# Feed-forward up-projections: two wide passes and a sum of halves against three passes of 256 columns, with the turned tokens moved by 96 bytes

## The chip, the core and the metric

The kernel runs on one core of one Trainium2 chip. The metric is the device time of one execution in microseconds (us); lower is better. The core has five engines that run side by side and meet through semaphores: TensorE (PE in the profile, its weight loads PEld), VectorE (DVE), ScalarE (ACT), GpSimd (POOL) and SyncE (SP), which here only starts transfers. On-chip data lies in SBUF (224 KiB in each of 128 partitions), and TensorE writes its results to eight PSUM banks of 512 fp32 columns each.

## The reference

256 tokens of width 1024 go through a first block (a hybrid mixer and a mixture of 32 experts) and then through two layers of a second block. What matters here is the feed-forward of the second block, which occurs four times (twice per layer), with d_ff = 2816 = 22 x 128:

```python
def swiglu(h, w1, w3, w2):
    return (jax.nn.silu(h @ w1) * (h @ w3)) @ w2

for l in range(DEPTH_2):                                   # 2
    x = x + 0.5 * swiglu(rmsnorm_2(x, ffn1_norm[l]), ffn1_w1[l], ffn1_w3[l], ffn1_w2[l])
    ... # hgrn2 and pooling mixer
    ... # attention over 256 memory tokens
    x = x + 0.5 * swiglu(rmsnorm_2(x, ffn2_norm[l]), ffn2_w1[l], ffn2_w3[l], ffn2_w2[l])
```

## The kernel before

**Split numbers.** Every dense product is made of fp32r matmuls on values split in two: `hi` is the value rounded to fp32r, `lo` is what is left. A product is hi x hi + hi x lo + lo x hi, all summed in PSUM. Weights come by SyncE's transfers of 1 MB into a ring of 8 slots; each transfer holds two chunks of 128 x 1024. ScalarE rounds a chunk to `chunk_hi` (L1145), VectorE makes `chunk_lo` (L1553), into 5 chunk buffers; `round_ahead` and `rest_ahead` do so up to 5 chunks ahead of use. TensorE waits for `chunk_lo` of a chunk and releases its buffer with `chunk_used`.

**Normed tokens.** Ahead of each stage TensorE turns the residual (L602) into PSUM, ScalarE writes the rounded, gained value to `normed_T` hi (L1172), and VectorE the remainder to `normed_T` lo (L1596). `normed_T` is one tensor of 2 x 8 x 256 fp32r elements per partition (`beside`, 16384 bytes), so that `both` can address hi and lo of one k as 2 x 256 columns. All tensors ahead of it in SBUF have sizes that are multiples of 128 bytes. The factor of the norm (one number per token) is worked out meanwhile; `spread` multiplies a diagonal with ones on TensorE (L614) to get it as a row, `take_row` copies it to SBUF (L1589), and it is multiplied in behind the product.

**The feed-forward (`ffn`).** For each of 22 column tiles f: two up tiles (j = 0 from w1, j = 1 from w3; each 8 steps of k, weights stationary, tokens moving), and then `down(f - 1)` with 12 matmuls of 512 columns (`hidden_split` stationary, the chunk of w2 moving; L536 to L538). An up tile is made by `wide_features`: in each k a high pass (L557) with `w.hi` and 512 moving columns (hi and lo of the tokens beside each other) into the two halves of a PSUM bank, and a low pass (L561) with `w.lo` and the 256 hi columns into the first half. So a bank holds a sum in two halves, and one f needs two banks of the four `loose` banks: two f are in flight, and f waits for `up_added` of f - 2. The other stages (mixer, hgrn, cross attention) use `features` instead: in each k three matmuls of 256 columns (`three`, L536 to L538) into half a bank.

VectorE's part of one f (L2032 to L2039): it adds the halves of both banks (`tensor_reduce`, L2032), waits for that, multiplies by the norm's row (L2034, `up_scaled`), waits for ScalarE's silu (L1384), multiplies it with the other part (L2036), waits for ScalarE's rounding into `hidden_split.hi` (L1388), and writes `hidden_split.lo` (L2038). `down(f)` waits for that.

**Order by hand.** All queues are written out by hand. In `ffn`, `spread` stands behind the tile f = 1, j = 0; then comes the tile f = 1, j = 1, a wait for `rms_row`, and `down(0)`. At the end come `down(20)` and `down(21)` behind the two tiles of f = 21.

**Others that touch `normed_T`.** The experts' stage keeps its one-hot matrices in it (`hot_of`), as moving operand of the gathers; `tokens` uses it as stationary operand; the memory tokens of the cross attention are turned into it too (`mem_T`).

Of the kernel before, what the change touches and what calls it, by code (L numbers as in the profile page):

```python
# [11 lines left out]
ALU = mybir.AluOpType  # L12
ACT = mybir.ActivationFunctionType
AX = mybir.AxisListType

P = 128
T = 256
TT = T // P
D = 1024
DT = D // P  # L20
# [39 lines left out]
CHUNKS = 5  # L60
# [211 lines left out]
def up_chunk(base, f, j):  # L272
    return base + j if f == 0 else base + 3 * f - 1 + j


def down_chunk(base, f):
    return base + min(3 * f + 4, 3 * (D_FF // P) - 1)
# [26 lines left out]
def tiles(x):  # L304
    return x.rearrange("p (a b) -> p a b", b=T)
# [19 lines left out]
def build(nc, a, out):  # L325
    with ExitStack() as ctx:
        def sb(name, *shape):
            return ctx.enter_context(nc.sbuf_tensor(name, list(shape), F32))

        def split(name, *shape):  # L330
            return Split(*(ctx.enter_context(nc.sbuf_tensor(f"{name}_{part}", list(shape), F32R))
                           for part in ("hi", "lo")))

        def beside(name):

            x = ctx.enter_context(nc.sbuf_tensor(name, [P, 2, DT, T], F32R))
            return Split(x[:, 0, :, :], x[:, 1, :, :], x[:, :, :, :].rearrange("p s k t -> p k s t"))
# [9 lines left out]
        chunks = [Split(*(nc.alloc_sbuf_tensor_at(f"chunk_{i}_{part}", [P, CHUNK], F32R,  # L347
                                                  offset=arena_at + ((RING + i) * 2 + j) * CHUNK * 4)
                          for j, part in enumerate(("hi", "lo"))))[:, :] for i in range(CHUNKS)]
        normed = beside("normed_T")  # L350
        mix_T = split("mix_T", P, DT, T)
        q_T = sb("q_T", P, DT, T)
        k_T = sb("k_T", P, DT, T)
# [30 lines left out]
        loose_banks = ctx.enter_context(nc.psum_tensor("loose_banks", [P, 4 * 512], F32))  # L384
        loose = [loose_banks[:, 512 * i:512 * (i + 1)] for i in range(4)]
# [23 lines left out]
        M, W = S.mark, S.at  # L409
# [25 lines left out]
        row, mem_row, mix_row = attn[:, 2, 0:T], attn[:, 2, T:2 * T], scratch[1][:, 512:512 + T]  # L435
# [7 lines left out]
        def on_pair(x):  # L443
            return x.unsqueeze(1).broadcast_to([P, 2, T])
# [89 lines left out]
        def tensor_program(e):  # L534
            def three(out_ap, lhs, rhs, first, last):
                e.matmul(out_ap, lhs.hi, rhs.hi, start=first, stop=False)  # L536
                e.matmul(out_ap, lhs.hi, rhs.lo, start=False, stop=False)  # L537
                return e.matmul(out_ap, lhs.lo, rhs.hi, start=False, stop=last)  # L538

            def features(n, out_ap, src, key=None):  # L540
                chunk = chunks[n % CHUNKS]
                w = Split(*(x.rearrange("p (t n) -> p t n", t=DT) for x in (chunk.hi, chunk.lo)))
                e.wait_ge(*W("chunk_lo", n))
                for k in range(DT):
                    if key and k % 2 == 0:
                        e.wait_ge(*W("normed_lo", key, k // 2))
                    last = three(out_ap, w[:, k, :], src[:, k, :], k == 0, k == DT - 1)
                last.then_inc(*M("chunk_used", n))

            def wide_features(n, bank, src, key=None):  # L550

                chunk = chunks[n % CHUNKS]
                w = Split(*(x.rearrange("p (t n) -> p t n", t=DT) for x in (chunk.hi, chunk.lo)))
                halves = tiles(bank)

                def high(k):
                    return e.matmul(halves, w.hi[:, k, :], src.both[:, k, :, :], start=(k == 0), stop=(k == DT - 1),  # L557
                                    skip_group_check=True)

                def low(k):  # L560
                    return e.matmul(halves[:, 0, :], w.lo[:, k, :], src.hi[:, k, :], start=False, stop=False,  # L561
                                    skip_group_check=True)

                e.wait_ge(*W("chunk_lo", n))
                for k in range(DT):
                    if key and k % 2 == 0:
                        e.wait_ge(*W("normed_lo", key, k // 2))
                    last = [step(k) for step in ((high, low) if k == 0 else (low, high))][-1]
                last.then_inc(*M("chunk_used", n))

            def tokens(n, outs, src, pair):
# [35 lines left out]
            def norm(r):  # L607
                turn(r, resid, DT, lambda t: residual(r, t))

            def spread(r, diagonal):  # L610

                e.wait_ge(*W("diagonal", r))
                for t in range(TT):
                    last = e.matmul(row_bank(r)[:, t * P:(t + 1) * P], ones, diagonal[:, t * P:(t + 1) * P], start=True,  # L614
                                    stop=True)
                last.then_inc(*M("rms_spread", r))
# [54 lines left out]
            def mixer():  # L671
# [17 lines left out]
                for j in range(2):  # L689
                    features(n + 2 + j, y_banks[3][:, j * T:(j + 1) * T], normed)  # L690
# [289 lines left out]
            def ffn(r):  # L980
                n0, n_f = base[r], D_FF // P
                norm(r)

                def down(f):
                    n = down_chunk(n0, f)
                    e.wait_ge(*W("hidden_lo", r, f))
                    e.wait_ge(*W("chunk_lo", n))
                    for t in range(TT):
                        for half in range(2):
                            last = three(y_banks[2 * t + half][:, :], hidden_split[:, f % 2, t * P:(t + 1) * P],  # L990
                                         chunks[n % CHUNKS][:, half * 512:(half + 1) * 512], f == 0, f == n_f - 1)
                        if f == n_f - 1 and t == 0:
                            last.then_inc(*M("half_fed", r))
                    last.then_inc(*M("chunk_used", n))

                for f in range(n_f):
                    if f > 1:
                        e.wait_ge(*W("up_added", r, f - 2))
                    for j in range(2):
                        wide_features(up_chunk(n0, f, j), loose[f % 2 * 2 + j], normed, r if f == j == 0 else None)  # L1000
                        if f == 1 and j == 0:
                            spread(r, scratch[3] if r == "ffn1_0" else gain_row)
                    if f == 1:
                        e.wait_ge(*W("rms_row", r))
                    if f:
                        down(f - 1)
                down(n_f - 1)
# [536 lines left out]
        def vector_program(e):  # L1544
# [56 lines left out]
            def norm(r, dst, gain):  # L1601
                turned_lo("normed_lo", r, dst, gain, DT)
                inverse_rms(r)
# [412 lines left out]
            def ffn(r, gain):  # L2016
                n0, n_f = base[r], D_FF // P
                if r == "ffn1_0":
                    joint_norm(r)
                else:  # L2020
                    norm(r, normed, gain)
                    diagonals(r, gain_row)
                for f in range(n_f):
                    for j in range(2):
                        rest_ahead(up_chunk(n0, f, j))
                    if f == 0:
                        take_row(r)
                    s, h = silus[:, f % 4 * T:(f % 4 + 1) * T], hidden[:, f % 4 * T:(f % 4 + 1) * T]
                    up = scaled_up[f % 2][:, 0:2 * T]
                    e.wait_ge(*W("chunk_used", up_chunk(n0, f, 1)))  # L2030
                    parts = loose_banks[:, f % 2 * 1024:(f % 2 + 1) * 1024].rearrange("p (j s t) -> p j t s", s=2, t=T)
                    e.tensor_reduce(tiles(up), parts, AX.X, ALU.add).then_inc(*M("up_added", r, f))  # L2032
                    e.wait_ge(*W("up_added", r, f))
                    e.tensor_tensor(tiles(up), tiles(up), on_pair(row), ALU.mult).then_inc(*M("up_scaled", r, f))  # L2034
                    e.wait_ge(*W("silu", r, f))
                    e.tensor_tensor(h, s, up[:, T:2 * T], ALU.mult).then_inc(*M("hidden", r, f))  # L2036
                    e.wait_ge(*W("hidden_hi", r, f))
                    e.tensor_tensor(hidden_split.lo[:, f % 2, :], h, hidden_split.hi[:, f % 2, :].bitcast(F32),  # L2038
                                    ALU.subtract).then_inc(*M("hidden_lo", r, f))  # L2039
                    if f:  # L2040
                        rest_ahead(down_chunk(n0, f - 1))
                add_outputs("fed", (r,), (W("half_fed", r), W("chunk_used", down_chunk(n0, n_f - 1))), 0.5)
# [314 lines left out]
```

## Time and profile before

| | us |
|---|---|
| Median of 3 runs (1959.36 to 1960.78) | 1959.76 |
| The profiled execution | 1957.88 |
| Its span in the profile | 1956.0 |
| Time around the span (1957.88 - 1956.0) | 1.88 |
| PE busy | 1786.6 (91%) |
| DVE busy | 1080.1 (55%) |
| ACT busy | 764.9 (39%) |

The page of the profile cuts the span into 40 slices. Its row `PEclk` shows the clock granted to TensorE in tenths of full speed (9 is 90% or more), full speed being 2.4 GHz and the level below it 1.2 GHz. The stages in order are: the first mixer (0 to about 185 us), the router and the experts (to about 690), feed-forward 1 of layer 0 (695 to 883), hgrn and cross attention of layer 0 (885 to 1128), feed-forward 2 of layer 0 (1130 to 1318), feed-forward 1 of layer 1 (1321 to 1508), hgrn and cross attention of layer 1, and feed-forward 2 of layer 1 (1757 to 1944).

A matmul's duration in the trace overlaps with the one behind it. How long a pass holds TensorE is therefore read from the distance between the starts of neighbouring passes, called the pitch below.

### The profile page before, as it was taken

What the parts mean: (1) busy time and instruction counts of PE and PEld (TensorE: products, weight loads), DVE (VectorE), ACT (ScalarE), POOL (GpSimd) and SP (SyncE); (2) the same over time, 40 slices, a digit from 0 to 9 for tenths busy, and PEclk for the clock granted to TensorE, in tenths of its full rate; (3) what the DMA queues carried; (4) which work ended last, traced back from release to release, by engine and by line L of the source; (5) the groups of instructions that cost most, each with busy time, mean ns of one, the idle gap of its engine ahead of it and who ended that gap; (6) DMA issues with size and microseconds to landing.
All of it is one profiled execution on the core that took longest, in us unless ns stands there. A gap on an engine that the chain in (4) does not pass through costs nothing.

```text
span 1956.0 us, 23596 instructions
## 1 busy us (share of the span) xinstructions
PE 1786.6 (91%) x9558; PEld 1360.3 (70%) x9558; DVE 1080.1 (55%) x1468; ACT 764.9 (39%) x1121; POOL 38.1 (2%) x32
## 2 busy tenths in 40 slices
PE   7988799889898889998889999999999798989997
PEld 6856444343343378888779778888888778978886
DVE  5654311111110177777865477777777785547775
ACT  6444211101010154446445454445445644554443
POOL 0000000000000000000300000000000020000000
PEclk9977799999999989999999999999999899999999
DMA  9414399999999965563345246554555434525540
GB/s 337 143 43 151 156 421 421 421 421 421 421 421 421 408 225 194 194 210 126 123 143 179 87 163 194 186 187 153 194 194 173 155 93 166 173 87 171 190 156 33
DMA packets 194976, 428.16 MB, mean 219 GB/s; under 512 B 9888, under 2 KB 136112, under 8 KB 170288
## 3 DMA queue, kind: packets, MB, share of 16 engines
q1 hardware_dynamic: 192976, 422.92, 59.4%
q10 hardware_dynamic: 1888, 3.67, 0.6%
q8 instruction: 79, 1.29, 0.3%
q14 instruction: 33, 0.27, 0.0%
HBM read 425.52 MB, written 1.05 MB: 218 GB/s over the span
## 4 chain that ended last, share of the span: by engine, by line
PE 71%; DMA 13%; DVE 9%; ACT 4%; issue 3%; DVEq 0%; ACTq 0%; SPq 0%
PE loose_banks L557 17%; DMA arena<-in_expert_w 13%; PE loose_banks L561 8%; PE bank L536 8%; PE bank L537 7%; PE bank L538 7%; PE loose_banks L865 6%; DVE chunk_lo L1553 2%; PE loose_banks L536 2%; PE loose_banks L538 2%; PE loose_banks L537 2%; PE loose_banks L902 2%; PE loose_banks L602 1%; ACT chunk_hi L1145 1%; PE loose_banks L842 1%
## 5 line engine op out<-in xcount | busy, mean ns | idle before, releaser
L1553 DVE TENSOR_TENSOR chunk_lo<-arena,chunk_hi 128x1024 fp32r<-128x1024 f32 x416 | 509.6, 1253 | 163.0 <-ACT chunk_hi L1145 160.4
L557 PE MATMUL loose_banks<-normed_T,chunk_hi 128*128 128x512 f32 x1408 | 495.3, 396 | 4.6 <-DVE normed_T L1596 4.6
L1145 ACT ACTIVATE chunk_hi<-arena 128x1024 fp32r<-128x1024 f32 x416 | 424.3, 1051 | 136.7 <-PE bank L538 70.4
L561 PE MATMUL loose_banks<-normed_T,chunk_lo 128*128 128x256 f32 x1408 | 364.6, 279 | 0.0
L557 PEld LDWEIGHTS loose_banks<-normed_T,chunk_hi 128*128 128x128 f32 x1408 | 257.9, 188 | 55.9 <-issue 5.6
L561 PEld LDWEIGHTS loose_banks<-normed_T,chunk_lo 128*128 128x128 f32 x1408 | 265.3, 188 | 15.9
L536 PE MATMUL bank<-chunk_hi,mix_T_hi 128*128 128x512 f32 x512 | 203.0, 396 | 12.5 <-issue 7.0
L537 PE MATMUL bank<-chunk_lo,mix_T_hi 128*128 128x512 f32 x512 | 200.4, 391 | 0.0
L538 PE MATMUL bank<-chunk_hi,mix_T_lo 128*128 128x512 f32 x512 | 200.2, 391 | 0.0
L1384 ACT ACTIVATE scratch<-scratch 128x256 f32<-128x256 f32 x88 | 36.8, 418 | 322.0 <-DVE scratch L2034 322.0
L1968 DVE TENSOR_TENSOR scratch<-scratch,loose_banks 128x512 f32<-128x512 f32 x16 | 11.0, 689 | 228.3 <-issue 214.1
L865 PE MATMUL loose_banks<-arena,v_tok 128*64 128x512 f32 x512 | 116.3, 594 | 21.8 <-DMA arena<-in_expert_w 21.8
L865 PE MATMUL loose_banks<-arena,q_T 128*64 128x512 f32 x512 | 116.4, 594 | 11.8 <-DMA arena<-in_expert_w 10.3
L902 PE MATMUL loose_banks<-arena,scratch 128*64 128x512 f32 x512 | 113.4, 595 | 10.8 <-issue 10.8
L2032 DVE TENSOR_REDUCE scratch<-loose_banks 128x512 f32<-128x1024 f32 x88 | 107.6, 1223 | 27.6 <-PE loose_banks L557 27.3
L536 PEld LDWEIGHTS bank<-chunk_hi,mix_T_hi 128*128 128x128 f32 x512 | 97.0, 189 | 33.5 <-issue 8.7
L538 PEld LDWEIGHTS bank<-chunk_hi,mix_T_lo 128*128 128x128 f32 x512 | 96.8, 189 | 20.9
L537 PEld LDWEIGHTS bank<-chunk_lo,mix_T_hi 128*128 128x128 f32 x512 | 96.9, 189 | 20.1
L865 PEld LDWEIGHTS loose_banks<-arena,v_tok 128*64 128x64 f32 x512 | 40.5, 137 | 94.7 <-issue 94.7
L865 PEld LDWEIGHTS loose_banks<-arena,q_T 128*64 128x64 f32 x512 | 40.5, 137 | 84.2 <-issue 65.7
L536 PE MATMUL loose_banks<-normed_T,chunk_hi 128*128 128x256 f32 x320 | 91.3, 285 | 2.6 <-DVE normed_T L1596 2.6
L902 PEld LDWEIGHTS loose_banks<-arena,scratch 128*64 128x64 f32 x512 | 41.0, 137 | 72.6 <-issue 72.6
(330 smaller groups left out, 2418.3 us busy)
## 6 DMA issues: line engine op xcount, KB each, us to landing
arena<-in_expert_w SPq DMA_DIRECT2D x192, 1024.0 KB, 24.1
arena<-in_ffn_w SPq DMA_DIRECT2D x132, 1024.0 KB, 5.3
arena<-in_w_in SPq DMA_DIRECT2D x32, 1024.0 KB, 6.9
arena<-in_xa_wkv SPq DMA_DIRECT2D x16, 1024.0 KB, 5.3
arena<-in_w_out SPq DMA_DIRECT2D x12, 1024.0 KB, 5.7
arena<-in_xa_wq SPq DMA_DIRECT2D x8, 1024.0 KB, 5.0
arena<-in_xa_wo SPq DMA_DIRECT2D x8, 1024.0 KB, 5.0
k_T<-in_mem ACTq DMA_DIRECT2D x2, 1024.0 KB, 4.9
```

What stands on the lines that cost most here:

```text
L536: e.matmul(out_ap, lhs.hi, rhs.hi, start=first, stop=False)
L537: e.matmul(out_ap, lhs.hi, rhs.lo, start=False, stop=False)
L538: return e.matmul(out_ap, lhs.lo, rhs.hi, start=False, stop=last)
L557: return e.matmul(halves, w.hi[:, k, :], src.both[:, k, :, :], start=(k == 0), stop=(k == DT - 1), skip_group_check=True)
L561: return e.matmul(halves[:, 0, :], w.lo[:, k, :], src.hi[:, k, :], start=False, stop=False, skip_group_check=True)
L602: last = e.transpose(loose[k // 2][:, k % 2 * T + t * P:k % 2 * T + (t + 1) * P], src[:, t, k * P:(k + 1) * P], ident)
L865: last = e.matmul(bank[i * SLOTS:(i + 1) * SLOTS, :], x_T[k][:, at + i * SLOTS:at + (i + 1) * SLOTS], expert_tile(pair, i, matrix, k), sta ...
L902: last = e.matmul(down_bank(pair, column)[i * SLOTS:(i + 1) * SLOTS, :], hidden_T[:, at:at + SLOTS], expert_tile(pair, i, 2, j)[:, column ...
L1145: e.activation(chunk_part(c, chunks[c % CHUNKS].hi), chunk_source(c), ACT.Copy).then_inc(*M("chunk_hi", c))
L1384: e.activation(s, scaled_up[f % 2][:, 0:T], ACT.Silu).then_inc(*M("silu", r, f))
L1553: e.tensor_tensor(lo, chunk_source(c), hi.bitcast(F32), ALU.subtract).then_inc(*M("chunk_lo", c))
L2032: e.tensor_reduce(tiles(up), parts, AX.X, ALU.add).then_inc(*M("up_added", r, f))
```

## The change

The tile's two passes (512 and 256 columns) become the three of 256 columns that the other stages use; each tile then fills half a bank, so one `loose` bank holds both tiles of one f, and four f are in flight. VectorE's sum of halves goes, and its multiplication by the row reads PSUM. The wait of TensorE ahead of a tile's bank is for `up_scaled` of f - 4. `normed_T` gets 96 bytes ahead of it and 32 bytes behind it, so that it alone starts 96 bytes behind a multiple of 128; all tensors behind it keep their place within 128 bytes.

```diff
+        sb("off_by_96_bytes", P, 24)
         normed = beside("normed_T")
+        sb("back_by_32_bytes", P, 8)
...
-            def wide_features(n, bank, src, key=None):
-
-                chunk = chunks[n % CHUNKS]
-                w = Split(*(x.rearrange("p (t n) -> p t n", t=DT) for x in (chunk.hi, chunk.lo)))
-                halves = tiles(bank)
-
-                def high(k):
-                    return e.matmul(halves, w.hi[:, k, :], src.both[:, k, :, :], start=(k == 0), stop=(k == DT - 1),
-                                    skip_group_check=True)
-
-                def low(k):
-                    return e.matmul(halves[:, 0, :], w.lo[:, k, :], src.hi[:, k, :], start=False, stop=False,
-                                    skip_group_check=True)
-
-                e.wait_ge(*W("chunk_lo", n))
-                for k in range(DT):
-                    if key and k % 2 == 0:
-                        e.wait_ge(*W("normed_lo", key, k // 2))
-                    last = [step(k) for step in ((high, low) if k == 0 else (low, high))][-1]
...
                 for f in range(n_f):
-                    if f > 1:
-                        e.wait_ge(*W("up_added", r, f - 2))
+                    if f > 3:
+                        e.wait_ge(*W("up_scaled", r, f - 4))
                     for j in range(2):
-                        wide_features(up_chunk(n0, f, j), loose[f % 2 * 2 + j], normed, r if f == j == 0 else None)
+                        features(up_chunk(n0, f, j), loose[f % 4][:, j * T:(j + 1) * T], normed,
+                                 r if f == j == 0 else None)
...
                     up = scaled_up[f % 2][:, 0:2 * T]
                     e.wait_ge(*W("chunk_used", up_chunk(n0, f, 1)))
-                    parts = loose_banks[:, f % 2 * 1024:(f % 2 + 1) * 1024].rearrange("p (j s t) -> p j t s", s=2, t=T)
-                    e.tensor_reduce(tiles(up), parts, AX.X, ALU.add).then_inc(*M("up_added", r, f))
-                    e.wait_ge(*W("up_added", r, f))
-                    e.tensor_tensor(tiles(up), tiles(up), on_pair(row), ALU.mult).then_inc(*M("up_scaled", r, f))
+                    e.tensor_tensor(tiles(up), tiles(loose[f % 4]), on_pair(row), ALU.mult).then_inc(
+                        *M("up_scaled", r, f))
```

## Rows read from the trace of the kernel before

**Rows 1.** The page, chain that ended last: shares of the span by line

```profile
PE loose_banks L557 17%; DMA arena<-in_expert_w 13%; PE loose_banks L561 8%; PE bank L536 8%; PE bank L537 7%; PE bank L538 7%; PE loose_banks L865 6%; DVE chunk_lo L1553 2%; PE loose_banks L536 2%; PE loose_banks L538 2%; PE loose_banks L537 2%; PE loose_banks L902 2%; PE loose_banks L602 1%; ACT chunk_hi L1145 1%; PE loose_banks L842 1%
```

**Rows 2.** Stretches: length, busy PE, PEld, DVE, ACT, POOL (x), clock, DMA share, GB/s

```profile
205.00:691.00 486.00, 429.21 (x1966) 191.74 (x1966) 70.48 (x110) 58.38 (x123) 0.00 (x0) 0.98 0.97 400
...
1130.00:1318.00 188.00, 184.92 (x977) 157.57 (x978) 144.44 (x169) 88.77 (x121) 0.00 (x0) 1.00 0.56 180
```

**Rows 3.** PE's groups by shape: times, busy us, mean ns, idle before

```profile
L557 PE MATMUL loose_banks<-normed_T,chunk_hi 128*128 128x512 f32 x1408 | 495.3, 396 | 4.6 <-DVE normed_T L1596 4.6
...
L536 PE MATMUL loose_banks<-normed_T,chunk_hi 128*128 128x256 f32 x320 | 91.3, 285 | 2.6 <-DVE normed_T L1596 2.6
```

**Rows 4.** Timeline of PE (start us, us), a feed-forward: tile j=1, down, j=0

```profile
1159.05 0.27 PE L561 MATMUL loose_banks<-normed_T,chunk_lo 128*128 128x256 f32 x1
...
1159.74 0.27 PE L561 MATMUL loose_banks<-normed_T,chunk_lo 128*128 128x256 f32 x1
1159.85 0.40 PE L557 MATMUL loose_banks<-normed_T,chunk_hi 128*128 128x512 f32 x1
...
1160.78 0.39 PE L536 MATMUL bank<-chunk_hi,mix_T_hi 128*128 128x512 f32 x1
...
1163.50 0.39 PE L557 MATMUL loose_banks<-normed_T,chunk_hi 128*128 128x512 f32 x1
...
1163.96 0.40 PE L557 MATMUL loose_banks<-normed_T,chunk_hi 128*128 128x512 f32 x1
...
1166.08 0.63 PE L557 MATMUL loose_banks<-normed_T,chunk_hi 128*128 128x512 f32 x2
```

**Rows 5.** Timeline of PE, three-pass tiles over memory tokens: 17 pitches

```profile
1019.91 0.28 PE L538 MATMUL loose_banks<-normed_T,chunk_lo 128*128 128x256 f32 x1
...
1021.95 0.28 PE L537 MATMUL loose_banks<-normed_T,chunk_hi 128*128 128x256 f32 x1
```

**Rows 6.** Timeline of PE, three-pass tiles early on: 10 pitches

```profile
15.70 0.41 PE L537 MATMUL bank<-normed_T,chunk_hi 128*128 128x256 f32 x1
...
17.84 0.41 PE L538 MATMUL bank<-normed_T,chunk_lo 128*128 128x256 f32 x1
```

**Rows 7.** Timeline of PE: plain fp32, 16 turnings of 128 columns in a row

```profile
1036.45 1.97 PE L602 MATMUL loose_banks<-constants,resid 128*128 128x128 f32 x16 [0.78 <-DVE k_T L2137]
```

**Rows 8.** Timeline, start of a feed-forward: from the row to down(0)

```profile
1139.71 0.42 DVE L1589 COPY attn<-bank 128x256 f32<-128x256 f32 x1 [1.71 <-PE bank L614]
...
1140.16 1.22 DVE L2032 TENSOR_REDUCE scratch<-loose_banks 128x512 f32<-128x1024 f32 x1
...
1141.42 0.69 DVE L2034 TENSOR_TENSOR scratch<-scratch,attn 128x512 f32<-128x512 f32 x1
...
1144.04 0.47 PE L536 MATMUL bank<-chunk_hi,mix_T_hi 128*128 128x512 f32 x1 [1.54 <-issue]
```

**Rows 9.** Timeline, end of a feed-forward: down(20), the last sum, down(21)

```profile
1310.42 0.39 PE L536 MATMUL bank<-chunk_hi,mix_T_hi 128*128 128x512 f32 x1
...
1310.62 1.22 DVE L2032 TENSOR_REDUCE scratch<-loose_banks 128x512 f32<-128x1024 f32 x1 [0.40 <-PE loose_banks L557]
...
1314.44 0.50 PE L536 MATMUL bank<-chunk_hi,mix_T_hi 128*128 128x512 f32 x1 [1.14 <-DVE mix_T_lo L2038]
```

**Rows 10.** Line L2137: times, duration ns min/median/max, first and last start, shapes

```profile
L2137 DVE TENSOR_TENSOR k_T<-loose_banks,attn x8: 691/692/693, 1018.9 to 1664.5; 128x512 f32<-128x512 f32 x8
```

**Rows 11.** PE's waits: us in total, times, longest

```profile
PE loose_banks L631 <- DVE mix_T_lo L2104: 11.4, 2, 7.2
...
PE bank L536 <- issue: 7.0, 4, 2.4
...
PE bank L536 <- DVE mix_T_lo L2038: 4.5, 4, 1.1
```

More of the change, by code:

```diff
@@ L547, in features @@
                     last = three(out_ap, w[:, k, :], src[:, k, :], k == 0, k == DT - 1)
-                last.then_inc(*M("chunk_used", n))
-            def wide_features(n, bank, src, key=None):
-                chunk = chunks[n % CHUNKS]
-                w = Split(*(x.rearrange("p (t n) -> p t n", t=DT) for x in (chunk.hi, chunk.lo)))
-                halves = tiles(bank)
-                def high(k):
-                    return e.matmul(halves, w.hi[:, k, :], src.both[:, k, :, :], start=(k == 0), stop=(k == DT - 1),
-                                    skip_group_check=True)
-                def low(k):
-                    return e.matmul(halves[:, 0, :], w.lo[:, k, :], src.hi[:, k, :], start=False, stop=False,
-                                    skip_group_check=True)
-                e.wait_ge(*W("chunk_lo", n))
-                for k in range(DT):
-                    if key and k % 2 == 0:
-                        e.wait_ge(*W("normed_lo", key, k // 2))
-                    last = [step(k) for step in ((high, low) if k == 0 else (low, high))][-1]
                 last.then_inc(*M("chunk_used", n))
```

## The prediction

> **What bounds the kernel now.** I read the page's chain first: the work that ended last is TensorE's own for most of the span, and the two passes that the change replaces, L557 and L561, carry 25% of it [rows 1]. Then the stretches: in one whole feed-forward PE is busy 184.9 of 188.0 us at a granted clock of 1.00, the full 2.4 GHz; DVE is busy 144.4, ACT 88.8, and the transfers move 180 GB/s, where the experts' stretch reaches 400 [rows 2]. So a feed-forward is bound by how fast TensorE takes its passes, and DVE, ACT and DMA have slack. The groups give the counts: 1408 high passes, as many low ones, and 320 groups of three passes elsewhere with the same moving tensor [rows 3]. 1408 = 4 feed-forwards x 44 tiles x 8 steps of k. Last I read pitches, since durations overlap, and the two places where a feed-forward's TensorE stands still.
>
> **The pitch now.** A j = 1 tile takes five steps of k from 1159.05 to 1160.78, that is 0.346 us a step; a j = 0 tile six steps from 1163.96 to 1166.08, 0.353 us [rows 4]. The mean is 0.350. The 768 columns of a step need 0.320 at 2.4 GHz, so 0.030 is lost over two passes, 0.015 each. The twelve passes of 512 columns of a down take 2.72 us (1160.78 to 1163.50), 0.2267 each, of which the columns need 0.2133: again 0.013 lost [rows 4]. The three-pass tiles: 17 pitches in 2.04 us, 0.120 each, of which 0.1067 are columns: 0.013 lost [rows 5]. So the loss goes by the pass and its weight load, not by the column. At the lower clock it is gone: ten pitches take 2.14 us, 0.214, and 256 columns at 1.2 GHz need 0.2133 [rows 6].
>
> **Two passes become three.** The columns stay (512 + 256 = 3 x 256). At today's pitch a step costs 3 x 0.120 = 0.360 in place of 0.350: +0.010. Not all steps count. The first tile of a stage is paced by DVE's making of `normed_T`, and the tile f = 1, j = 1 lies beside the DVE chain that runs from the row to down(0) [rows 8]. 42 of 44 tiles are left: 4 x 42 x 8 = 1344 steps, +13.4 us.
>
> **The sum of halves goes.** 88 sums of 1.22 us and a step of 0.04 to the next (1140.16 to 1141.42: 1.26) leave DVE. The multiplication behind it then reads PSUM in place of SBUF; the same form from PSUM takes 0.692 at L2137 [rows 10], the one from SBUF 0.69 [rows 8], so that costs nothing. In the middle of a stage all of this lies beside TensorE's work and is worth nothing. It counts at two places. At the start, down(0) waits for the chain from the copy of the row at 1139.71 to 1144.04, in which PE stands 1.54 us [rows 8]; the four such waits are 7.0 us [rows 11]. The chain gets 1.26 shorter, less than each of these waits, so it is worth all of it: 4 x 1.26 = -5.0. At the end, down(20) from 1310.42 covers 2.73 us of the chain from the last tile to down(21) at 1314.44, and PE stands 1.14 [rows 9], 4.5 us in four stages [rows 11]. With 1.26 less the chain is as long as the cover: -4.5. What is late next is down(20) itself. Together -9.5.
>
> **Four in flight.** The wait for `up_added` of f - 2 has no row among PE's waits: the sum of f - 2 is over long before the tile of f starts. Its successor (`up_scaled` of f - 4) lies a further 16 us back. Nothing won, nothing lost. A faster TensorE asks for chunks sooner: at 8.1 us per f, 1.5 MB are 190 GB/s, and ACT and DVE would be busy some 4 and 5 of 8.1 us. No new bound.
>
> **The 96 bytes.** No row shows a moving operand of an fp32r pass at another place within 128 bytes, so I bound the effect. Now weights and tokens both start at a multiple of 128 in every pass. The loss of 0.013 could be the two reads (tokens of this pass, weights of the next) getting in each other's way, or a fixed cost of changing weights. For the first speaks that it goes with the weight load, that it is absent at half the column rate [rows 6], that it moves with the phase (0.346 against 0.353 for the same operands, banks apart), and that a low pass of 256 columns can be followed after 0.11 (1159.74 to 1159.85) while a weight load runs beside it [rows 4]. Against it: the high pass behind then takes the more, so that the mean stays at 0.013 in the fast tiles. The bounds of the pitch: below, 256 columns at 2.4 GHz, 0.1067. Above, the slow tile: it loses 0.0165 a pass (0.353 - 0.320, halved) where the fast one loses 0.013; I let the offset cost the same 0.0033 on top, 0.1233. The plain fp32 turnings, which load 128 weights per 128 columns, have a pitch of 0.113 ((1.97 - 0.27) / 15, 0.27 being one turning's own length) [rows 7]: weights alone can be taken that fast. I take 0.112, next to both this and the 0.11 of the low pass. A step is then 0.336: 1344 x (0.336 - 0.350) = -18.8 us instead of +13.4.
>
> The 960 passes of hgrn and memory tiles have the same moving tensor, without a change in their code: 960 x 0.008 = 7.7 us at most. In hgrn TensorE afterwards waits for DVE anyway (11.4 us in two stages [rows 11]), which swallows a part; I take -5.0. Where the turned tokens are stationary or the transfers set the time (experts: DMA share 0.97 [rows 2]) I count nothing.
>
> On this the Trainium skill, "TensorE: Matmul & The Clock Gate", has two rules. In "Step-by-step: what each phase is for" it says that TensorE has two independent SBUF read ports and that loading the next weights doesn't steal read bandwidth from the running matmul. By this rule the offset gives nothing and the time is that of rival A below; the trace neither shows nor excludes it. "Back-to-back issue gap" gives N / 2.4 + 2.5 ns, an estimate of 109 ns for 256 columns and 216 for 512; the rows here show 120 and 227, so the trace disagrees for fp32r at these addresses. A pitch of 109 would make the time about 1911 us by the same sum.
>
> **The sum.** -18.8 - 9.5 - 5.0 = -33.3 against the profiled execution of 1957.9 (span 1956.0, 1.9 around it): 1924.6. The median stands 1.9 above the profiled execution: 1926.5.
>
> **Rivals.**
> A, the offset does nothing (a fixed cost per weight change). +13.4 - 9.5 = +3.9: 1963.7. For it: the mean loss of 0.013 at three widths and patterns, the same to a nanosecond [rows 4, 5]. This is where the gain off the path is eaten by one more pass per step.
> B, the offset makes the reads collide more: 1024 bytes from 96 touch nine groups of 128 bytes instead of eight. The place is each of the 1344 steps, the price 3 x 0.0033 on top of the +0.010: 1344 x 0.020 = +26.9, the other tiles 960 x 0.0033 = +3.2, less 9.5: +20.6, 1980. It turns to slower from a pitch of 0.119 on (1344 x (3p - 0.350) + 960 (p - 0.120) = 9.5 gives p = 0.1189).
> C, the offset lifts nearly all of the loss, pitch 0.109: 1344 x -0.023 = -30.9, 960 x -0.011 = -10.6 of which 8 on the path, -9.5: 1911.
> D, the change's sum of halves isn't on the path at all (the stalls are of another cause, as "issue" hints): then 9.5 is missing from any of these. The lengths of the DVE chain fit the stalls to 0.1 us, so this gets little.
>
> **How the numbers follow.** Offset helps (my forecast and C, pitch below 0.118): 0.60, of which the forecast's neighbourhood 0.35 and C 0.25. A: 0.27. B: 0.13. What a measurement here can tell from no change is about 0.2%, 3.9 us; A lies right at that bound (taking 0.350 a little high or low moves it across), so I give 0.17 of it to "same" and 0.10 to "slower". Faster 0.60, same 0.17, slower 0.23. The range goes from just under C, 1908, to 1975, most of the way to B.
>
> **What would show each step.** PE's groups: L557 and L561 gone, L536 to L538 with 1408 + 320 passes each into `loose_banks`. The timeline in a feed-forward: the pitch of 256-column passes, 0.112 or 0.120 or above; the same for the memory tiles, whose code is unchanged, so that they show the offset by itself. L2032 gone, DVE's busy time down by 108 us. "L536 <- issue" down from 7.0 to 2.0, and the wait for L2038 near nothing. The distance from one f to the next, now 16 x 0.350 + 2.72 = 8.3, at 8.1. The prediction is wrong if the offset changes the pitch of passes where the turned tokens are stationary, or of the downs, which touch no byte of them, or if the pitch depends on a phase that neither tile shows now.

## The result, and the profile after

The changed kernel takes 1969.68 us in the median of five runs (1966.84 to 1971.83), the kernel before 1959.36 in the same five: a ratio of 1.0048, with a 95% interval of 1.0034 to 1.0062. It is slower by 10.3 us, where the forecast was 1926.5. The profiled execution took 1971.83, at a span of 1970.0; that is the slowest of the five, 14.0 above the span of before.

The page of the kernel after: busy PE, PEld, DVE, ACT, POOL with their instructions, then PE's largest groups, which answer to [rows 3].

```profile
PE 1812.9 (92%) x10966; PEld 1440.3 (73%) x10966; DVE 974.2 (49%) x1380; ACT 766.3 (39%) x1121; POOL 38.2 (2%) x32
...
L538 PE MATMUL loose_banks<-normed_T,chunk_hi 128*128 128x256 f32 x1728 | 488.0, 282 | 7.5 <-DVE normed_T L1578 7.5
L540 PE MATMUL loose_banks<-normed_T,chunk_lo 128*128 128x256 f32 x1728 | 488.2, 283 | 0.0
L539 PE MATMUL loose_banks<-normed_T,chunk_hi 128*128 128x256 f32 x1728 | 486.4, 281 | 0.0
...
L538 PE MATMUL bank<-chunk_hi,mix_T_hi 128*128 128x512 f32 x512 | 205.3, 401 | 2.6 <-issue 1.7 <-DVE mix_T_lo L1771 0.9
```

The change did what it says: 1408 + 320 groups of three passes, DVE 105.9 us less busy, and the four waits named "issue" ahead of down(0) down from 7.0 to 1.7 us [rows 11]. The wait for L2038 ahead of down(21) has no row any more. The stretch of [rows 2], cut at the same times; in this trace feed-forward 2 of layer 0 starts at 1135.2, so the first 5 us belong to the stage ahead:

```profile
1130.00:1318.00 188.00, 186.49 (x1322) 174.79 (x1321) 115.26 (x143) 88.84 (x122) 0.00 (x0) 1.00 0.56 183
```

The timeline of PE in it, a down, two tiles, the next down, as [rows 4]:

```profile
1164.86 0.39 PE L538 MATMUL bank<-chunk_hi,mix_T_hi 128*128 128x512 f32 x1
...
1167.65 0.28 PE L538 MATMUL loose_banks<-normed_T,chunk_hi 128*128 128x256 f32 x1
...
1173.39 0.39 PE L538 MATMUL bank<-chunk_hi,mix_T_hi 128*128 128x512 f32 x1
```

The 48 passes of 256 take 5.74 us, 0.1196 each: what three passes took elsewhere before [rows 5]; the offset brought nothing. And the 12 passes of the down, which the change doesn't touch, take 2.79 us where they took 2.72 [rows 4]: 0.2325 each in place of 0.2267. All passes of 512 columns with a chunk moving are slower like this, in the first mixer too: over the whole trace those with mix_T as weights went from 227 to 232 ns, those with normed_T as weights from 228 to 234 (means of the pitches at the full clock).

The two places where TensorE stood still, timeline of the kernel after, as [rows 8] and [rows 9]:

```profile
1144.64 0.43 DVE L1571 COPY attn<-bank 128x256 f32<-128x256 f32 x1 [1.87 <-PE bank L595]
...
1145.10 0.69 DVE L2013 TENSOR_TENSOR scratch<-loose_banks,attn 128x512 f32<-128x512 f32 x1
...
1147.71 0.47 PE L538 MATMUL bank<-chunk_hi,mix_T_hi 128*128 128x512 f32 x1 [0.23 <-issue]
...
1318.46 0.39 PE L538 MATMUL bank<-chunk_hi,mix_T_hi 128*128 128x512 f32 x1
...
1321.25 0.48 PE L538 MATMUL bank<-chunk_hi,mix_T_hi 128*128 128x512 f32 x1
```

From the copy of the row to down(0) it is 3.07 us, before 4.33; from down(20) to down(21) 2.79 without a wait, before 4.02.

### The profile page after: what moved, and what is told of

Same layout as the page of the kernel before. It is cut to its first block, busy times and chain, and to the rows that moved or that the text cites. A ratio compares the mean times of both kernels' runs of the same rounds, so it can differ in the third digit from the quotient of the medians.

```text
span 1970.0 us, 26316 instructions
## 1 busy us (share of the span) xinstructions
PE 1812.9 (92%) x10966; PEld 1440.3 (73%) x10966; DVE 974.2 (49%) x1380; ACT 766.3 (39%) x1121; POOL 38.2 (2%) x32
## 4 chain that ended last, share of the span: by engine, by line
PE 72%; DMA 13%; DVE 8%; ACT 3%; issue 3%; DVEq 0%; ACTq 0%; SPq 0%
DMA arena<-in_expert_w 13%; PE loose_banks L538 11%; PE loose_banks L540 11%; PE loose_banks L539 11%; PE bank L538 8%; PE bank L540 8%; PE bank L539 8%; PE loose_banks L846 6%; DVE chunk_lo L1535 2%; PE loose_banks L883 2%; PE loose_banks L583 1%; ACT chunk_hi L1127 1%; PE loose_banks L823 1%; PE loose_banks L612 1%; PE loose_banks L825 1%
## 5 line engine op out<-in xcount | busy, mean ns | idle before, releaser
L538 PE MATMUL loose_banks<-normed_T,chunk_hi 128*128 128x256 f32 x1728 | 488.0, 282 | 7.5 <-DVE normed_T L1578 7.5
L540 PE MATMUL loose_banks<-normed_T,chunk_lo 128*128 128x256 f32 x1728 | 488.2, 283 | 0.0
L539 PE MATMUL loose_banks<-normed_T,chunk_hi 128*128 128x256 f32 x1728 | 486.4, 281 | 0.0
L538 PEld LDWEIGHTS loose_banks<-normed_T,chunk_hi 128*128 128x128 f32 x1728 | 326.1, 189 | 12.5 <-issue 8.7
L539 PEld LDWEIGHTS loose_banks<-normed_T,chunk_hi 128*128 128x128 f32 x1728 | 326.1, 189 | 3.5
L540 PEld LDWEIGHTS loose_banks<-normed_T,chunk_lo 128*128 128x128 f32 x1728 | 323.7, 187 | 0.0
```

## The experiments

**The two reads at chosen addresses (m1_offsets).** A kernel of its own: 48 passes per line, weights of 128 x 128, the moving operand 8192 bytes behind them plus a displacement; both in one array `room` of 4-byte elements.

```python
            # L60, displacement 0:   room[:, 0:128] and room[:, 2048:2304]; L61: 32 bytes; L63: 96; L64: 128
            last = run(lambda i: e.matmul(banks[i % 2][:, 0:256], room[:, 0:128], room[:, 2048:2304], start=True, stop=True), 48)
            # L73 to L85: the same displacements with 512 columns (L77: 128 bytes, L81: 256); L98: both 96 bytes on
```

> A bench: back-to-back fp32r passes with 128 x 128 weights, 48 per case, over one rounded copy of x; the output is left empty of any computation (x is copied out). Cases: 256 and 512 moving columns, the moving operand 8192 bytes behind the weights plus 0, 32, 64, 96, 128, 160, 192, 224, 256, 384, 512, 1024, 2048; then the weights displaced instead, then both displaced alike. Theory 'relative place' (the two reads get in each other's way by their distance): 120 and 227 ns at distance 0, other values at some offsets, 233 at 128 for 512 columns, and both displaced alike is as at 0. Theory 'absolute place' (each read alone pays for where it starts): both displaced alike differs from 0 as much as one displaced. Theory 'fixed cost of a weight change': 120 and 227 ns in all cases.

Its timeline (start us, us, line, times). A case's pitch is the distance to the next case's start by 48.

```profile
24.59 5.92 PE L60 MATMUL bank<-room 128*128 128x256 f32 x48
30.36 5.82 PE L61 MATMUL bank<-room 128*128 128x256 f32 x48
36.01 5.82 PE L62 MATMUL bank<-room 128*128 128x256 f32 x48
41.67 5.91 PE L63 MATMUL bank<-room 128*128 128x256 f32 x48
47.42 5.86 PE L64 MATMUL bank<-room 128*128 128x256 f32 x48
...
98.87 11.07 PE L73 MATMUL bank<-room 128*128 128x512 f32 x48
109.78 11.37 PE L74 MATMUL bank<-room 128*128 128x512 f32 x48
...
143.19 11.36 PE L77 MATMUL bank<-room 128*128 128x512 f32 x48
154.39 11.40 PE L78 MATMUL bank<-room 128*128 128x512 f32 x48
...
188.01 11.05 PE L81 MATMUL bank<-room 128*128 128x512 f32 x48
198.90 11.36 PE L82 MATMUL bank<-room 128*128 128x512 f32 x48
...
338.14 11.08 PE L98 MATMUL bank<-room 128*128 128x512 f32 x48
349.06 11.07 PE L99 MATMUL bank<-room 128*128 128x512 f32 x48
```

256 columns: 120.2 ns at displacement 0 (5.77 us by 48), 117.7 at 32 bytes, 119.8 at 96, the very value that the change chose. 512 columns: 227.3 at 0, 233.3 at 128 (L77), and again 226.9 at 256 (L81) and 233.1 at 384 (L82); at 512, 1024 and 2048 it was 227 too. With both operands 96 bytes on (L98) it is 227.5, as at 0. So the distance between the two operands counts, modulo 256 bytes, not where either lies: "relative place". That the two reads get in each other's way, as the theory says, fits this; m1 shows the dependence on the distance and not its cause. The unit of 128 bytes, by which the change keeps the rest in place, isn't the one that counts.

**The parts of the change (e1, e2, e3, e5).** e1 takes both paddings out of the changed kernel. e2 puts only them into the kernel before. e3 moves only what lies behind `normed_T`:

```diff
         normed = beside("normed_T")
+        sb("off_by_128_bytes", P, 32)
```

e5 is the changed kernel with `sb("back_by_160_bytes", P, 40)` in place of the 32 bytes behind.

> The changed kernel without the two paddings: three passes and four tiles in flight only. Theory 'relative place': the passes of 512 columns come back from 232 to 234 ns to 227 to 228, the passes of 256 stay at 120, and the time is that of rival A, 1963 us (before plus 3.9). Theory 'neighbours' (a three-pass tile leaves TensorE in a phase that costs the downs): the downs stay at 232 and the time at 1969.

> The kernel before with the two paddings only (normed_T at 96 bytes behind a multiple of 128, everything behind it 128 bytes further). Theory 'relative place': 512-column passes at 232 to 234 ns, 1536 + 528 of them by some 5.5 ns = +11 us less what is hidden, so 1966 to 1971 us if the wide tiles keep their 350 ns a step. Theory 'neighbours': 227 ns and about 1959 to 1960 us.

> The kernel before with 128 bytes behind normed_T and nothing ahead of it: normed_T stays, mix_T and all behind it move by 128 bytes. Theory 'relative place': only the passes with mix_T as weights (1536) go from 227 to 232, those with normed_T as weights (528) and the wide tiles stay; +5 x 1536 = +7.7 us at most, about 1966. If the offset of 96 is what matters, nothing changes: 1959 to 1960.

> The changed kernel with 160 bytes behind normed_T in place of 32, so that normed_T stays 96 bytes behind a multiple of 256 but all else lies at the distance of before. Theory 'distance modulo 256': the downs are back at 229 (as with three passes alone), passes with normed_T as weights stay at 234 (528 x 6 = +3.2 us, less what is hidden), the 256-column passes at 120: 1963.1 + 1 to 3 = 1964 to 1966. If only the 96 bytes cost anything, this is as slow as the changed kernel, 1969.7.

| | median us | to before, 95% interval | a down of 12 passes |
|---|---|---|---|
| changed kernel | 1969.68 | 1.0048 (1.0034 to 1.0062) | 2.79 |
| e1: three passes alone | 1963.08 | 1.0013 (1.0004 to 1.0023) | 2.74 |
| e2: paddings alone | 1965.93 | 1.0036 (1.0022 to 1.0049) | 2.79 |
| e3: all behind normed_T by 128 | 1965.16 | 1.0030 (1.0020 to 1.0039) | 2.80 |
| e5: three passes, 96 and 160 | 1968.17 | 1.0049 (1.0035 to 1.0063) | 2.76 |

The timeline of a down and what follows it, in e1:

```profile
1167.85 0.40 PE L536 MATMUL bank<-chunk_hi,mix_T_hi 128*128 128x512 f32 x1
...
1170.59 0.28 PE L536 MATMUL loose_banks<-normed_T,chunk_hi 128*128 128x256 f32 x1
```

The same in e3:

```profile
1161.30 0.40 PE L537 MATMUL bank<-chunk_hi,mix_T_hi 128*128 128x512 f32 x1
...
1164.10 0.39 PE L558 MATMUL loose_banks<-normed_T,chunk_hi 128*128 128x512 f32 x1
```

Three passes alone give what was said of rival A, 1963; the tiles at 120. Against the kernel before in the same round (1959.98) that is +3.1 us, and the paddings alone (e2) are +6.0, at the lower edge of the 1966 to 1971 that was expected, with the downs at 2.79 as in the changed kernel. The two parts add up to 9.1 of its 10.3. The 128 bytes behind `normed_T` alone cost 5 us, with no three passes anywhere: in e3 a down takes 0.233 us a pass, while passes with normed_T as weights, which e3 leaves in place, stay at 228 ns. The theory "neighbours" has a small part: after a three-pass tile a down begins slower, 229 ns on average in e1 against 227, some 2 us in all. e5 is a miss in time: 1968.2 (1965.6 to 1972.1) where 1964 to 1966 was expected, no different from the changed kernel. Its trace shows the expected pitches, downs at 230 ns, normed_T as weights at 234, tiles at 120. But with the downs 0.02 us shorter than in the changed kernel (2.76 against 2.78 on average), the two tiles behind are 0.01 longer (5.76 against 5.75), so that one f takes 8.53 us in both. Its four feed-forwards take 754.9 us together, against 755.7 in the changed kernel and 753.0 in e1. And its six times fall in two groups, 1965.6 to 1966.3 (the profiled one is of these) and 1970.0 to 1972.1; what makes the second wasn't found. So how the cost of the paddings divides between the two kinds of 512-column passes stays open: e3 gives 5.2 us to those with mix_T as weights, by the medians of e5 and the changed kernel it is at most 1.5.

**The sum of halves (e4).** The kernel before, without padding, with three passes and a direct multiplication at the first and last f alone:

```diff
-                        wide_features(up_chunk(n0, f, j), loose[f % 2 * 2 + j], normed, r if f == j == 0 else None)
+                        bank, key = loose[f % 2 * 2 + j], r if f == j == 0 else None
+                        if f in (0, n_f - 1):
+                            features(up_chunk(n0, f, j), bank[:, 0:T], normed, key)
+                        else:
+                            wide_features(up_chunk(n0, f, j), bank, normed, key)
...
+                    if f in (0, n_f - 1):
+                        e.tensor_tensor(tiles(up), parts[:, :, :, 0], on_pair(row), ALU.mult).then_inc(
+                            *M("up_scaled", r, f))
...
```

The other f keep the sum and the multiplication of before, and the tile of f = 2 waits for `up_scaled` of f = 0, which has no sum to wait for.

> The kernel before (no padding, wide tiles and sums) but for the first and the last f of each feed-forward, which are made with three passes and multiplied straight from PSUM. If the sum of halves costs 9.5 us at the two ends and nothing between, this gives the 9.5 us for 96 steps at +10 ns (+1.0): 1951.3 us, with the two waits ahead of down(0) and down(21) at 2.0 and 0 us. If the stalls are of another cause (rival D), nothing: 1960 to 1961.

1947.83 us, ratio 0.9943 (0.9931 to 0.9956): 3.5 us faster than expected. PE's waits:

```profile
PE bank L536 <- issue: 1.9, 4, 1.1
```

Before it was 7.0 us [rows 11]; the wait for L2038 is gone, and from down(20) to down(21) it is 2.77 us in all four. In the trace the first three feed-forwards are each 2.3 us shorter than before (190.1, 188.1 and 188.5 from one stage's start to the next against 192.4, 190.4 and 190.8), 9.2 for four. The median shows 12. The feed-forwards account for 9 of these and the remaining 3 aren't explained: outside the feed-forwards the code is the same, and there the two profiled executions differ stage by stage in both directions (the first mixer 1.9 us shorter, hgrn and cross attention 2.4 shorter in layer 0 and 2.8 longer in layer 1).

**The kernel's patterns (m2_patterns).** Distances within the arrays and steps of k as in the kernel. L66 to L80: three passes with the tokens displaced by 0, 32, ... 224 bytes; L82 to L96: low and high pass; L98 to L112: tokens as weights. 16 steps each.

> A bench with the kernel's own patterns and distances within its arrays (chunk hi and lo 4096 bytes apart, token hi and lo 8192 apart, steps of k of 512 and 1024 bytes), 16 steps per case, tokens displaced by 0, 32, 64, 96, 128, 160, 192, 224 bytes; nothing of the reference is computed, x is copied out. Patterns: three passes of 256 with tokens moving, low pass of 256 plus high pass of 512 with tokens moving, 512 columns of a chunk moving with tokens as weights. Theory 'distance modulo 256': at 0 the three patterns take 360, 350 and 227 ns a step or pass as in the kernel; at 96 three passes gain nothing (120.0 each, as in the first bench), at 64 they take 3 x 117.8 = 353; tokens as weights take 233 or 234 at every distance but 0. Rival: the step of k blurs all of it and the patterns take the same at all displacements.

```profile
27.34 5.92 PE L66 MATMUL bank<-room 128*128 128x256 f32 x48
33.10 5.82 PE L68 MATMUL bank<-room 128*128 128x256 f32 x48
...
61.56 5.82 PE L78 MATMUL bank<-room 128*128 128x256 f32 x48
67.21 5.84 PE L80 MATMUL bank<-room 128*128 128x256 f32 x48
...
72.89 5.82 PE L82 MATMUL bank<-room 128*128 128x256 f32 x32
78.54 5.71 PE L84 MATMUL bank<-room 128*128 128x256 f32 x32
84.09 5.82 PE L86 MATMUL bank<-room 128*128 128x256 f32 x32
...
140.12 3.84 PE L110 MATMUL bank<-room 128*128 128x512 f32 x16
143.80 3.89 PE L112 MATMUL bank<-room 128*128 128x512 f32 x16
```

A step of three passes takes 360 ns at 0 (5.76 by 16), 353 at 192 (L78) and, in the lines left out, 359 to 360 at 96. A wide step takes 353 at 0 and 347 at 32 (L84). Tokens as weights take 229 to 230 at 192 (L110) and 232 to 234 at 32 to 160, so 233 or 234 "at every distance but 0" was wrong for 192. There the weights lie 192 bytes on, so that the moving operand is 64 bytes on modulo 256, where m1 has 229 too.

**The right distance in the kernel (e6, e7).** e6 is the changed kernel with `normed_T` 192 bytes behind a multiple of 256, and 64 bytes behind it, so that all else is in its old place. e7 is e4 with 32 and 224 bytes.

> The changed kernel with normed_T 192 bytes behind a multiple of 256 (64 bytes behind it, so that all else is where it was). By the benches (distance modulo 256) at 192 three passes take 353.4 ns a step in place of 360, and passes with tokens as weights 229.2 in place of 226.7. So the feed-forwards gain 1344 x 6.6 ns = 8.9 us on three passes alone (1963.1), the hgrn and memory tiles 1 to 2, and tokens as weights cost 528 x 2.5 ns = 1.3: 1953 to 1956 us. If the bench's pattern doesn't carry over to the kernel (other chunks' distances, other engines at work, the phase after a down), it stays at 1963 to 1966.

> The first and last f in three passes, the others wide (the fastest so far, 1947.8), and normed_T 32 bytes behind a multiple of 256 with 224 bytes behind it. By the bench a wide step takes 346.7 ns at 32 in place of 350 to 353, three passes 353.4, passes with tokens as weights 233.5 in place of 227. Gain 1280 x 3.3 = 4.2 in the wide tiles, 1 to 2 in the hgrn and memory tiles, loss 528 x 6.5 = 3.4: about 1945 us, within 2 of the one without. If only the distance 0 is good for a kernel as a whole, it is slower than 1947.8.

e6: 1948.66, ratio 0.9943 (0.9930 to 0.9957), some 5 us better than expected. e7: 1948.47, ratio 0.9943 (0.9929 to 0.9957), where 1945 was expected, and not different from e4: the middle of a feed-forward, from f = 2 to down(20), took 163.4 us against 163.7 in e4, so the bench's gain of a wide step didn't carry over, and passes with tokens as weights rose to 233 ns. In e6 the tiles of the feed-forward behave as in the bench (timeline of PE):

```profile
1161.92 0.39 PE L538 MATMUL bank<-chunk_hi,mix_T_hi 128*128 128x512 f32 x1
...
1164.64 0.28 PE L538 MATMUL loose_banks<-normed_T,chunk_hi 128*128 128x256 f32 x1
...
1170.30 0.39 PE L538 MATMUL bank<-chunk_hi,mix_T_hi 128*128 128x512 f32 x1
```

5.66 us by 48 is 117.9 ns, and the down is back at 2.72. But 17 of the 20 hgrn and memory tiles of each layer, the same code at the same distance, ended at 113.3 ns a pass, here 72 passes in 8.16 us:

```profile
1014.10 0.28 PE L538 MATMUL loose_banks<-normed_T,chunk_hi 128*128 128x256 f32 x1
...
1022.26 0.28 PE L538 MATMUL loose_banks<-normed_T,chunk_hi 128*128 128x256 f32 x1
```

By count these 34 tiles gain 34 x 24 x 6.7 ns = 5.5 us (an estimate), where the expectation had 1 to 2: most of the 5 us.

**How a tile is entered (m3_entry).** Each case: a down of 12 passes, an entry, 48 passes of 256. Two of its cases at 192 bytes:

```python
            last = [e.matmul(banks[1][:, 0:512], room[:, 6400:6528], room[:, 0:512], start=True, stop=True)][-1]       # L67, then L68
            last = [e.matmul(banks[1][:, 0:256], room[:, 6400:6528], room[:, 0:256], start=True, stop=True),
                    e.matmul(banks[1][:, 256:512], room[:, 6400:6528], room[:, 256:512], start=True, stop=True)][-1]  # L71, then L72
```

> A bench of how three-pass tiles are entered (x is copied out, nothing of the reference is computed). Each case: 12 passes of 512 columns at distance 0 (a down), then an entry, then 48 passes of 256 columns in the kernel's pattern, tokens displaced by 192 or 64 bytes and some others. Entries: none; the last pass of 512 split in 256+256, 384+128, 128+384, 192+320; one or two plain fp32 passes of 128 columns; an extra fp32r pass of 32, 64, 128, 192 columns; the first pass of 256 split in two. In the kernel at 192 the tiles behind a down ran at 117.8 ns a pass, and the same code in the hgrn and memory stages, behind the plain fp32 passes of the row, at 113.3. Theory 'two stable rhythms at one address': at 192 some entries give 113.3 and others 117.8, and each stays to the end of its 48 passes; behind plain fp32 passes it is 113.3. Rival 'it is something else in those stages' (other engines, other chunk buffers): 117.8 for every entry. At distance 0 both say 120.

```profile
29.97 5.82 PE L68 MATMUL bank<-room 128*128 128x256 f32 x48
35.62 2.66 PE L70 MATMUL bank<-room 128*128 128x512 f32 x11
...
38.35 5.62 PE L72 MATMUL bank<-room 128*128 128x256 f32 x48
43.81 2.67 PE L74 MATMUL bank<-room 128*128 128x512 f32 x11
```

Behind a whole pass of 512 the 48 take 5.65 us (117.8 ns each, to the end); behind the same pass split in two of 256 they take 5.46, and the last 24 of them 113.3 each. At 192 bytes six of twelve entries end in 113.3 (also 384+128, 128+384, two plain fp32 passes, an extra pass of 64 columns, the first pass split), six near 117.8; one plain fp32 pass is among the slow, so "behind plain fp32 passes" was too simple. At 64 bytes there are the same two rhythms with other entries (an extra pass of 32 or of 192 columns). At 32, 128 and 160 bytes too the three entries tried end at two pitches, 116.7 and 117.8, 120.0 and 118.6, 118.5 and 117.4. At distance 0 all three entries end at 120.0, and so they do at 96. No case here ended between 113.3 and 116.7.

**The entry in the kernel (e8, e9).** The last pass of each down but the last in two halves; e8 on e6 (192 bytes), e9 on e1 (no padding):

```diff
+                            if t == half == 1 and f < n_f - 1:
+                                e.matmul(out_ap, lhs.hi, rhs.hi, start=f == 0, stop=False)
+                                e.matmul(out_ap, lhs.hi, rhs.lo, start=False, stop=False)
+                                for c in (slice(0, 256), slice(256, 512)):
+                                    last = e.matmul(out_ap[:, c], lhs.lo, rhs.hi[:, c], start=False,
+                                                    stop=False, skip_group_check=True)
...
```

> e6 (three passes, normed_T 192 bytes behind a multiple of 256) with the last 512-column pass of each down but the last split in two of 256. By the bench of entries the tiles behind then run at 113.3 ns a pass instead of 117.8: 1280 steps x 13.4 ns = -17 us, for 84 split passes at +13 ns (+1.1): 1948.7 - 16 = 1932 to 1933 us, and the three-pass rows of the feed-forward at 113 to 114. Rival (the rhythm doesn't hold in the kernel, with two tiles between downs and other engines at work): 117.8 as before and 1949 to 1950.

> The same split in e1 (three passes, no padding, all at distance 0). By the bench of entries distance 0 has one rhythm, 120.0, whatever the entry: 1963.1 + 1.1 = 1964 us. If the split by itself brings the gain, it is 1947.

e8: 1933.69 us, ratio 0.9874 (0.9858 to 0.9889), within 1 us of what was expected and the fastest kernel of the study, 25.7 us under the one before. e9: 1962.38, ratio 1.0023 (1.0013 to 1.0032), as e1. So the split gains 15 us at the one distance and nothing at the other. e8's timeline of PE:

```profile
1165.81 0.39 PE L538 MATMUL bank<-chunk_hi,mix_T_hi 128*128 128x512 f32 x1
...
1168.55 0.29 PE L538 MATMUL loose_banks<-normed_T,chunk_hi 128*128 128x256 f32 x1
...
1174.01 0.39 PE L538 MATMUL bank<-chunk_hi,mix_T_hi 128*128 128x512 f32 x1
```

5.46 us for 48 passes: 113.8 ns. The same place in e9, at 5.76 us:

```profile
1161.40 0.28 PE L536 MATMUL loose_banks<-normed_T,chunk_hi 128*128 128x256 f32 x1
...
1167.16 0.40 PE L536 MATMUL bank<-chunk_hi,mix_T_hi 128*128 128x512 f32 x1
```

The split itself costs 21 ns a down (2.741 us against 2.720 in e6). And the rhythm can turn the other way in a stage that the edit doesn't touch: nine of the hgrn tiles of layer 0, at 113.3 ns in e6, ran at 117.8 in e8.

## Why the prediction was wrong

**The step that failed: "I take 0.112".** I took the pitch that the offset brings as 112 ns, next to the fastest low pass, while rows showed only operands at distance 0. Measured is 119.6 to 120: at 96 bytes, modulo 256, three passes gain nothing (m1: 119.8; the kernel after: 5.74 us by 48). That turns -18.8 into +13 and takes -5.0 away. What I argued from, that the place of one operand against the other matters, stands: the pitch goes by the distance between them (m1), and at 192 bytes the changed kernel gains 0.57% (e6). That the two reads collide is still an argument and no measurement. The pitch I forecast exists too, 113.3 (e6's memory tiles, e8's feed-forwards), but it takes the right distance and the right entry; the change has neither. What failed is the step from "the reads get in each other's way" to "at 96 bytes they do so less": no row had another distance, and the 0.60 given to a gain rested on that. Once settled, the benches span 113.3 to 120.2 ns for 256 columns and 226.7 to 234.3 for 512.

**What no step had: the passes that the change doesn't touch.** I held everything behind `normed_T` for unmoved because it keeps its place within 128 bytes. The period is 256. So mix_T as weights went from distance 0 to 128 of its chunks and normed_T as weights to 96. From the traces: 1536 passes by 4.9 ns and 528 by 6 are +10.7 us by count, some 2 of which e1 shows without any padding. I had named it only as what would make the prediction wrong. e3 shows the first of the two by itself, and less arrives than the count says: +5.2 us in the medians for 1536 passes that are 5.6 ns slower (8.6).

**Right: one more pass per step, +13.4.** e1 is the change without its offset: 1963.08 where rival A said 1963.7, +3.1 us in its round where A said +3.9. The middle of a feed-forward, from f = 2 to down(20), grew by 3.7 us in e1, 14.8 in four, of which 13 are the 0.010 a step and 2 the downs that begin slower behind a three-pass tile.

**Right: the sum of halves, -9.5, at both ends and nowhere else.** After: 1.23 less from down(20) to down(21), and 1.26 less from the row to down(0), of which 1.09 arrive in three of the four stages and 1.25 in the first (12.55 us from the stage's first tile to down(0), before 13.64), since the row itself comes later; in four stages 9.4. e4 separates it from all else and rules out rival D.

**Rival B** had the sign and twice the size (+20.6 forecast, +10.3 measured), and the wrong place, so that its nearness is luck: it let the tiles of 256 pay, and those that paid were the 512-column passes. Its argument from nine groups of 128 bytes fell with m1, where both operands 96 bytes on cost nothing. The pitch from which the sum turns to slower comes out at 0.1192 from the equation given, not 0.1189; no chance hangs on it.

The sum against the profiled span: +13 for the passes, -9.4 for the ends, +10.7 for the 512-column passes, together +14.3; the span grew by 14.0. Of this the four feed-forwards are 8.2 us (747.5 before, 755.7 after), and that part repeats from stage to stage to 0.2 us. The other 5.8 lie outside them, where single executions differ by several us with no cause that was found, so that the sum hits the span partly by luck. By the medians it is 10.3: the profiled execution before lies 1.9 below its median, the one after is the slowest of five. The counts lie above the medians in e1 too (+6 against +3.1) and in e4 (-9.2 against -11.9); these 3 us stay open.

The Trainium skill, "TensorE: Matmul & The Clock Gate", says under "Step-by-step: what each phase is for" that the two read ports are independent and that loading weights doesn't steal read bandwidth from the running matmul. m1 speaks against that for fp32r: with the same instructions and only the address changed, 512 columns take 227 or 233 ns. The rule of "Back-to-back issue gap", N / 2.4 + 2.5 ns, which the page gives for an isolated matmul, makes 216 and 109 as an estimate; the best measured here are 226.7 and 113.3.

## What to carry to other kernels

An address in SBUF can be a tuning parameter of fp32r matmuls: measure the pitch over the distance between weights and moving operand first, in a bench of a few hundred passes, because a place that helps one pattern (three passes at 192 bytes) may cost another (512 columns, everything but multiples of 256). Padding one tensor moves all behind it, so look at the rest modulo the period that the bench shows, and look in the trace after at the passes whose code didn't change. And a small extra cost ahead of a long run of equal passes can pay if it brings the run into its fast rhythm: here 21 ns a down for 194 ns in the two tiles behind it (e8 against e6). Do this by measurement alone: no run gives a rule for which entry leads to which rhythm.

## What the runs showed of the hardware that I had not expected

- The pitch of fp32r passes at 2.4 GHz depends on the distance of the two operands modulo 256 bytes: 256 columns 120.0 ns at 0, 117.8 at 32, 64 and 192, 119.7 to 120.2 at 96, 118.3 to 118.7 at 128, 160 and 224; 512 columns 226.7 at 0 and 256, 229 at 64, 233 to 234 at 32, 96, 128, 160, 192 and 224 (m1). Moving the weights by 64 bytes instead gives 117.8 and 233.3, so the sign counts too.
- At 192 bytes (and at 64) the same 48 passes have two stable rhythms, 117.8 and 113.3 ns, and which one holds is set by what ran just before; both last to the end of the 48 passes, in the bench and in the kernel. Wide steps in the kernel before show the like: 0.346 in one tile and 0.353 in the next, at the same distance [rows 4].
- Plain fp32 passes of 256 columns kept their 216 ns in every kernel here. Both operands of those that were looked at lie behind `normed_T` and moved together, so this doesn't say whether their pitch goes by the distance.

What the 256 bytes and the rhythms are in the chip stays open: no run looked at more than pitches.
